# Time-major sample tokens, four state groups, another order of TensorE, and two w_in low parts on VectorE

## The edit

Sample columns lie time by time (16 times of 8 streams), so a tap reads 128 contiguous columns. Histories are loaded in that order by three transfers instead of two. The states are turned in four groups (pool sample, pool prompt, conv sample, conv prompt) into one staging tile and stored with five transfers instead of eighteen; the 14 kept rows of the sample convolution state go from memory to memory. `make_lo` of the last two w_in tiles moves from GpSimd to VectorE between taps. TensorE does all four `mix` first, issues 6 warm-up products instead of 16, and turns the first block back after the first part of w_out; the turns of the other two blocks come in the middle of `w_out(0, 1)`. On VectorE the pooling low parts come after 15 pairs of taps, ahead of the first block's moments.

```diff
-STATES = [(True, 0, 4), (True, 4, 4), (True, 0, 0), (False, 0, 3), (False, 3, 3), (False, 6, 2), (False, 0, 0)]
-NST, NPST = len(STATES), 3
+STATES = [(True, True), (True, False), (False, True), (False, False)]
+NST, NPST = len(STATES), 2
...
         def c_sample(c, off, n):
-            return cext(c)[:, CHIST + SEQ:].rearrange("p (s t) -> p s t", t=CSEG)[:, :, off:off + n]
+            o = CHIST + SEQ + off * NSEQ
+            return cext(c)[:, o:o + n * NSEQ]
...
+            def keep_history(l):
+                sp.dma_start(a["new_conv_sample"][l][:, 0:CHIST - DSEQ, :], a["state_conv"][l][:, DSEQ:, :])\
+                  .then_inc(S["st_stored"], 16)
...
 # ScalarE
                 for g in range(NCB):
                     act.wait_ge(S["z_done"], 4 * l + g + 1)
-                    if g == 3:
-                        normalize(0)
                     act.activation(a_hi[:, (4 + g) * TOK:(5 + g) * TOK], ps[:, Z_BANK[g], 0:TOK], ACT.Copy,
...
+                normalize(0)
                 gain_silu(0)
...
 # VectorE
-                conv(l, (0, True, 10, TAPS), (0, False, 10, TAPS))
+                conv(l, (0, True, 10, 20), (0, False, 10, 20))
+                make_lo(dve, WIN_SLOT[l][4], GEN_WIN[l][WIN_SLOT[l][4]])
+                conv(l, (0, True, 20, TAPS), (0, False, 20, TAPS))
+                make_lo(dve, WIN_SLOT[l][5], GEN_WIN[l][WIN_SLOT[l][5]])
                 conv(l, (1, True, 0, 25), (1, False, 0, 25))
...
-                two(0, 19)
-                moments(l, 0)
-                two(19, 2)
-                shift(l, 0)
+                two(0, 15)
                 for g in range(NCB):
                     dve.wait_ge(S["z_hi"], 4 * l + g + 1)
...
+                    if g < 2:
+                        two(15 + g, 1)
+                two(17, 1)
+                moments(l, 0)
+                two(18, 2)
+                shift(l, 0)
+                two(20, 4)
                 c_low(l, 0)
                 two(24, 3)
                 conv(l, (3, False, 27, TAPS))
...
 # TensorE
-                mix(0)
+                for g in range(NCB):
+                    mix(g)
                 turn_y(0)
-                mix(1)
-                mix(2)
-                mix(3)
                 pe.wait_ge(lo_ready[WOUT_SLOT[0]], GEN_WOUT[l][0] + 1)
-                warm_mixers(8)
-                turn_back(0)
-                warm_mixers(8)
+                warm_mixers(6)
 
                 for g in range(NCB):
                     pe.wait_ge(S["z_lo"], 4 * l + g + 1)
                 w_out(0, 0)
+                turn_back(0)
                 w_out(1, 0)
+                pe.wait_ge(S["c_lo"], NTB * l + 1)
+                w_out(0, 1, (0,))
                 turn_y(1)
                 turn_y(2)
-                pe.wait_ge(S["c_lo"], NTB * l + 1)
-                w_out(0, 1).then_inc(S["y_blk"], 1)
+                w_out(0, 1, (1,)).then_inc(S["y_blk"], 1)
                 turn_back(1)
                 turn_back(2)
...
 # GpSimd
             def load_history(l):
-                pool.dma_start(hist[0:120, 0:2 * CH].rearrange("p (g c) -> p g c", g=2),
-                               a["state_conv"][l].rearrange("(g s) t c -> (s t) g c", g=2))\
-                    .then_inc(S["hist_loaded"], 16)
-                pool.dma_start(hist[0:120, 2 * CH:3 * CH], a["state_pool"][l].rearrange("s t c -> (s t) c"))\
+                conv = a["state_conv"][l].rearrange("s (g t) c -> g t s c", g=2)
+                for g in range(2):
+                    pool.dma_start(hist[0:120, g * CH:(g + 1) * CH], conv[g]).then_inc(S["hist_loaded"], 16)
+                pool.dma_start(hist[0:120, 2 * CH:3 * CH], a["state_pool"][l].rearrange("s t c -> t s c"))\
                     .then_inc(S["hist_loaded"], 16)
...
-                for s in WIN_SLOT[l][2:]:
-                    if l == 0 and s == 5:
-                        pool.wait_ge(S["prm_ready"], 1)
+                for s in WIN_SLOT[l][2:4]:
                     make_lo(pool, s, GEN_WIN[l][s])
                 for s in range(2):
                     make_lo(pool, WOUT_SLOT[s], GEN_WOUT[l][s])
...
                 pool.wait_ge(S["st_turned"], NST * l + NPST)
-                pool.wait_ge(S["stp_stored0"], 16 * (l + 1) * pst_stores(0))
```

More of the change, by code:

```diff
@@ L50 @@
 WOUT_SLOT = [0, 1, 4, 5]
-STATES = [(True, 0, 4), (True, 4, 4), (True, 0, 0), (False, 0, 3), (False, 3, 3), (False, 6, 2), (False, 0, 0)]
-NST, NPST = len(STATES), 3
-ST_BANK = [5, 2, 5, 6, 7, 0, 1]
-PST_BUF = [0, 1, 1]
+STATES = [(True, True), (True, False), (False, True), (False, False)]
+NST, NPST = len(STATES), 2
+STATE_STORES = NST + 1
+ST_BANK = [5, 2, 6, 7]
 Z_BANK = [6, 7, 0, 1]
@@ L60 @@
 Y_BANK = [6, 4, 0]
-LN_BANK = [5, 3, 2]
+LN_BANK = [3, 2, 3]
 LOGIT_ORDER = [0, 1, 2]
@@ L64 @@
 PLACE = [TB_ORDER.index(tb) for tb in range(NTB)]
-def state_stores(i):
-    return max(STATES[i][2], 1)
-CST_STORES = sum(max(n, 1) for pooled, _, n in STATES if not pooled)
 CONV_STEPS = 2 * TAPS + NCB * TAPS
-def pst_stores(b):
-    return sum(state_stores(i) for i in range(NPST) if PST_BUF[i] == b)
 GEN_WIN = [[0] * 6, [7, 7, 7, 7, 8, 7]]
@@ L154, in build @@
         win_b = place("win_b", 271, offset=s0 + 4704)
-        stage_p = [place("stage_p0", CH, offset=s0 + 3584), place("stage_p1", CH, offset=s0)]
-        stage_c = place("stage_c", 4 * CH, offset=at["raw"] + 2 * TILE * 4)
         y_cols = place("y_cols", NCB * TOK, offset=at["a_lo"])
+        stage = place("stage", NST * CH, offset=at["raw"] + 2 * TILE * 4)
         prm_rows = place("prm_rows", 3 * P, offset=at["w_lo"] + 5 * TILE * 4)
@@ L232, in c_sample @@
         def c_sample(c, off, n):
-            return cext(c)[:, CHIST + SEQ:].rearrange("p (s t) -> p s t", t=CSEG)[:, :, off:off + n]
+            o = CHIST + SEQ + off * NSEQ
+            return cext(c)[:, o:o + n * NSEQ]
         def p_sample(g, off, n):
-            return pext(g)[:, PHIST + SEQ:].rearrange("p (s t) -> p s t", t=PSEG)[:, :, off:off + n]
-        def streams(ap):
-            return ap.rearrange("p (s t) -> p s t", t=DSEQ)
+            o = PHIST + SEQ + off * NSEQ
+            return pext(g)[:, o:o + n * NSEQ]
         def sample_psum(c):
@@ L259, in state_rows, with stage_of @@
         def state_rows(i):
-            pooled, _, n = STATES[i]
-            rows, seg = (PHIST, PSEG) if pooled else (CHIST, CSEG)
-            return rows + seg * max(n - 1, 0)
+            pooled, sample = STATES[i]
+            return P if sample else PHIST if pooled else CHIST
         def state_cols(i, c):
-            pooled, s, n = STATES[i]
+            pooled, sample = STATES[i]
+            if sample:
+                return p_sample(c, PHIST, DSEQ) if pooled else c_sample(c, CHIST, DSEQ)
             e = pext(c) if pooled else cext(c)
-            hist_n, seg = (PHIST, PSEG) if pooled else (CHIST, CSEG)
-            o = SEQ if n == 0 else hist_n + SEQ + s * seg + DSEQ
-            return e[:, o:o + state_rows(i)]
+            return e[:, SEQ:SEQ + state_rows(i)]
+        def stage_of(i):
+            return stage[0:state_rows(i), i * CH:(i + 1) * CH]
         S = {n: sem(n) for n in (
@@ L284, in build @@
             "hist_loaded hist_turned hist_ready ext_zeroed "
-            "st_turned st_copied stp_stored0 stp_stored1 stc_stored "
+            "st_turned st_copied st_stored "
             "conv_step conv_a_done diag_ready pe_conv_done y_ready "
@@ L556, in store @@
             def store(l, i):
-                pooled, s0_, n = STATES[i]
+                pooled, sample = STATES[i]
+                kind, hist_n = ("pool", PHIST) if pooled else ("conv", CHIST)
                 sp.wait_ge(S["st_copied"], NST * l + i + 1)
[L559 to L566, removed]
+                if not sample:
+                    sp.dma_start(a[f"new_{kind}_prompt"][l][0], stage_of(i)).then_inc(S["st_stored"], 16)
+                    return
+                new = min(hist_n, DSEQ)
+                dst = a[f"new_{kind}_sample"][l].rearrange("s t c -> t s c")[hist_n - new:]
+                sp.dma_start(dst, stage_of(i)[(DSEQ - new) * NSEQ:, :]).then_inc(S["st_stored"], 16)
+            def keep_history(l):
+                sp.dma_start(a["new_conv_sample"][l][:, 0:CHIST - DSEQ, :], a["state_conv"][l][:, DSEQ:, :])\
+                  .then_inc(S["st_stored"], 16)
             xp = a["x_prompt"][0].rearrange("(t p) d -> t p d", p=P)
-            rows = [xp[0], xp[1], a["x_sample"].rearrange("s t d -> (s t) d")]
+            rows = [xp[0], xp[1], a["x_sample"].rearrange("s t d -> t s d")]
             for tb in TB_ORDER:
@@ L591, in _ @@
                     store(l, i)
-                sp.wait_ge(S["stc_stored"], 16 * CST_STORES * (l + 1))
+                keep_history(l)
+                sp.wait_ge(S["st_stored"], 16 * STATE_STORES * (l + 1))
                 if l == 0:
@@ L749, in _ @@
                     act.wait_ge(S["hist_turned"], NCB * l + c + 1)
```

(58 more changed lines are left out.)

## The computation

```python
def conv_group(a_hist, a_new, conv_w, conv_b, ln_g, ln_b):
    ext = jnp.concatenate([a_hist, a_new], axis=1)            # 30 rows of history
    y = depthwise_conv(ext, conv_w)                           # 31 taps
    y = jax.nn.silu(layer_norm(y + conv_b, ln_g, ln_b))
    return y, ext[:, -30:]                                    # new conv state

def pool_group(p_hist, p_new, pos0, pool_w, pool_scale):
    ext = jnp.concatenate([p_hist, p_new], axis=1)            # 15 rows of history
    d = window_means(ext, (2, 4, 8, 16)) - p_new              # one window for each of 4 groups
    z = jnp.einsum('blgc,gcd->blgd', d, pool_w)
    return z * pool_scale, ext[:, -15:]                       # new pool state

def mixer_layer(x, ...):
    u = rms_norm(x, norm_g) @ w_in
    a = u[..., :512] * jax.nn.sigmoid(u[..., 512:1024])
    c, new_conv = conv_group(conv_hist, a, ...)
    z, new_pool = pool_group(pool_hist, u[..., 1024:], ...)
    return x + concat([c, z]) @ w_out, new_conv, new_pool
```

## Where the time went without the edit

| | us |
|---|---|
| median of 3 runs | 1312.28 (1312.21 to 1314.02) |
| profiled execution, its own time | 1312.55 |
| its span | 1310.4 |
| PE busy | 1281.8 (98%) |
| DVE busy | 989.2 (75%) |
| ACT busy | 804.1 (61%) |
| POOL busy | 181.8 (14%) |
| mean granted TensorE clock | 0.997 of full speed |

### Its profile

The page is one execution under the profiler, slowest core; times in us unless marked ns, Lnnn a source line. Parts: engine busy times, 40 slices in busy tenths (PEclk is TensorE's granted clock), DMA queues, the critical chain, the costliest instruction groups (busy, mean ns, idle before and its releaser), DMA issues.

```text
span 1310.4 us, 15790 instructions
## 1 busy us (share of the span) xinstructions
PE 1281.8 (98%) x6218; PEld 1083.2 (83%) x6219; DVE 989.2 (75%) x1048; ACT 804.1 (61%) x822; POOL 181.8 (14%) x179
## 2 busy tenths in 40 slices
PE   7999999999999999999999999999999999999996
PEld 7988888888888998887788888888888888888884
DVE  5995533333334996779988889889888888888895
ACT  5673433322224576467777777777777777777772
POOL 3781200000001874300000000000000000000120
PEclk9999999999999999999999999999999999999998
DMA  9335796334242127499999999999999999999991
GB/s 305 118 104 196 300 409 205 129 128 128 96 142 74 66 70 238 152 403 389 392 396 387 394 396 387 388 383 382 390 367 391 389 376 388 382 372 375 387 383 53
DMA packets 180704, 373.73 MB, mean 285 GB/s; under 512 B 7172, under 2 KB 60868, under 8 KB 180630
## 3 DMA queue, kind: packets, MB, share of 16 engines
q1 hardware_dynamic: 169062, 336.31, 70.6%
q0 software_dynamic: 9344, 34.26, 6.9%
q10 hardware_dynamic: 2224, 2.18, 0.5%
HBM read 345.89 MB, written 26.82 MB: 284 GB/s over the span
## 4 chain that ended last, share of the span: by engine, by line
PE 79%; DVE 13%; DMA 4%; ACT 2%; issue 1%; POOL 0%; SPq 0%; DVEq 0%; ACTq 0%
PE ps L354 25%; PE ps L356 25%; PE ps L355 25%; DVE ps L1039 8%; DVE w_lo L331 3%; DMA raw<-in_moe_w_down 2%; PE ps L1605 1%; DMA raw<-in_moe_w_gate 1%; ACT w_hi L683 1%; DMA hist<-in_state_pool 1%; PE ps L1556 1%; DMA ext<-in_norm_mix 0%; PE ps L1637 0%; PE ps L1513 0%; DVE x L1137 0%
## 5 line engine op out<-in xcount | busy, mean ns | idle before, releaser
L331 DVE TENSOR_TENSOR w_lo<-raw,w_hi 128x2048 fp32r<-128x2048 f32 x300 | 685.4, 2290 | 121.6 <-ACT w_hi L683 77.1
L683 ACT ACTIVATE w_hi<-raw 128x2048 fp32r<-128x2048 f32 x264 | 505.9, 1918 | 147.0 <-PE ps L356 128.4
L354 PE MATMUL ps<-w_hi,xT_hi 128*128 128x512 f32 x704 | 279.8, 397 | 0.5 <-DVE xT_lo L1120 0.5
L356 PE MATMUL ps<-w_hi,xT_lo 128*128 128x512 f32 x704 | 274.9, 390 | 0.0
L355 PE MATMUL ps<-w_lo,xT_hi 128*128 128x512 f32 x704 | 274.2, 389 | 0.0
L356 PEld LDWEIGHTS ps<-w_hi,xT_lo 128*128 128x128 f32 x704 | 132.1, 188 | 28.7
L354 PEld LDWEIGHTS ps<-w_hi,xT_hi 128*128 128x128 f32 x704 | 132.2, 188 | 26.5 <-DVE xT_lo L1120 0.7
L355 PEld LDWEIGHTS ps<-w_lo,xT_hi 128*128 128x128 f32 x704 | 132.4, 188 | 26.1
L354 PE MATMUL ps<-w_hi,a_hi 128*128 128x512 f32 x360 | 141.4, 393 | 0.0
L356 PE MATMUL ps<-w_hi,a_lo 128*128 128x512 f32 x360 | 140.3, 390 | 0.0
L355 PE MATMUL ps<-w_lo,a_hi 128*128 128x512 f32 x360 | 140.1, 389 | 0.0
(11 more groups left out here) (208 smaller groups left out, 1521.3 us busy)
## 6 DMA issues: line engine op xcount, KB each, us to landing
raw<-in_moe_w_down SPq DMA_DIRECT2D x88, 1024.0 KB, 7.8
raw<-in_moe_w_gate SPq DMA_DIRECT2D x80, 1024.0 KB, 7.9
raw<-in_moe_w_up SPq DMA_DIRECT2D x80, 1024.0 KB, 7.6
x_rows<-ext POOLq DMA_DIRECT2D x6, 2048.0 KB, 25.2
raw<-in_w_in SPq DMA_DIRECT2D x11, 1024.0 KB, 7.7
raw<-in_dense_w_gate SPq DMA_DIRECT2D x11, 1024.0 KB, 5.6
raw<-in_dense_w_up SPq DMA_DIRECT2D x11, 1024.0 KB, 5.5
raw<-in_dense_w_down SPq DMA_DIRECT2D x11, 1024.0 KB, 5.7
```

The source lines that it names most:

```text
L331: dve.tensor_tensor(slot(w_lo, s), slot(raw, s), slot(w_hi, s).bitcast(F32), ALU.subtract)\
L354: pe.matmul(out, lh, rh, start=start, stop=False)
L356: return pe.matmul(out, ll, rh, start=False, stop=stop)
L683: act.activation(slot(w_hi, s), slot(raw, s), ACT.Copy).then_inc(hi_ready[s], 1)
```

## A guess before measuring

VectorE was taken to set the time until w_out starts, TensorE behind it; +1.3 us per layer, 2.6 us in all, plus perhaps 0.5 us for the history transfer, gave 1315.2 us, 8 times in 10 between 1310.5 and 1319.0.

## Measured

Change in run time: +0.79%.

The changed kernel takes 1323.09 us (median of 4 runs, 1322.78 to 1324.62), the kernel before 1312.24 us in the same comparison: a ratio of 1.0079, 95% interval 1.0067 to 1.0091. It is slower by 10.85 us; 2.9 us had been forecast.

The account below looks back on a forecast made before the run.

Parts of the forecast that it names:

- The cost on VectorE: In VectorE's tap stretch before w_out: two w_in low parts at 2.29 us each add 4.6 us per layer.
- Time-major taps give nothing: VectorE's sample taps: the strided 128-column tap (348 ns) already pays no extra, so contiguous columns were expected to save nothing.
- The new order gives back 4.4 us before w_out: VectorE before w_out: eight fewer taps (3.2 us) and later first-block moments (about 1.2 us); w_out starts about 0.2 us later.
- TensorE behind w_out, +1.1 us per layer: TensorE after w_out starts: 0.45 us for the first turn back between products, 0.65 us waiting for moments and normalizations.
- The forecast wait: TensorE behind w_out: 0.65 us per layer waiting for block moments and normalizations that too little work covers.
- The third history transfer, +0.5 us: Layer 0, where TensorE waits for the history loads: one more transfer adds perhaps 0.5 us, once.
- The sign: Whole kernel: slower, forecast 1315.2 us; chance of slower by over 0.2% 0.48, within 0.2% 0.34, faster 0.18.

Follow-up runs that it names:

- the kernel whose loads were unchanged: The kernel before with only the low parts of the last two w_in tiles moved to VectorE: 1328.27 us, a ratio of 1.0119.

## Afterwards

### Why the prediction was wrong

The main cause: two low parts of w_in tiles were put on VectorE, in the stretch where VectorE sets the start of the output projection w_out, and the first of them takes 5.05 us instead of 2.29 because GpSimd makes a low part at the same moment. With the two put back on GpSimd, and all else as changed, the kernel took 1311.36 us instead of 1323.09.

**The cost on VectorE: mis-sized.** The prediction charged two low parts at 2.29 us each, "+4.6 us of VectorE per layer", from rows in which VectorE's low parts ran while GpSimd made none. They measured 5.05 + 2.28 = 7.3 us. When GpSimd's low parts were made to wait for VectorE's, and nothing else was changed, the first fell to 2.29 us and the kernel to 1318.74 us. The 2.8 us per layer that this step missed are the larger part of the miss: 4.35 us of the 7.9 between the forecast and the measured time. The row of GpSimd's own low parts in the kernel before, 4.6 us each in the stretch where the new work was to go, could have raised the question. The Trainium skill states it as a rule (SBUF — State Buffer, Who interferes with whom): a VectorE instruction with two inputs in SBUF contends with a GpSimd instruction that reads SBUF. The trace agrees: a low part reads `raw` and `w_hi`, both in SBUF, and met it. A tap reads one tensor from SBUF and one from PSUM, and did not: 42 taps (of 128 and 256 columns by turns) took 13.75 us mostly beside GpSimd's low parts in the kernel before, 0.33 us each, and 20 of them took 6.60 us, also 0.33 each, in the changed one, three quarters of that without a GpSimd low part beside them.

**Time-major taps give nothing: right.** A sample tap takes 349 ns over contiguous columns and took 348 over strided ones, as the slope between 128 and 256 columns had said.

**The new order gives back 4.4 us before w_out: right.** With fewer taps and the first block's moments moved behind the pooling low parts, VectorE was to be done 4.4 us sooner. With the low parts back on GpSimd w_out started 4.12 us earlier than before the change, counted from VectorE's gating of the second channel group, which falls at the same point of each mixer; with them on VectorE but never beside GpSimd's it started where it did before (58.12 us against 58.13), where the prediction had 0.2 us later.

**TensorE behind w_out, +1.1 us per layer: low.** The prediction added 0.45 us for a turn back that falls between products and 0.65 us of waiting for the normalizations. From the start of w_out to the end of the mixer the changed kernel lost 1.9 us in layer 1. The turn back took 0.35 us. The forecast wait did not come in layer 1: the normalizations ended at 523.91 us, just before the turns back that need them (524.03). In its place w_out waited 0.66 us for a low part of GpSimd, which now stands behind the later moments of the first block; the prediction did not follow that engine's order. The same wait of 0.66 us stands in the kernel with the low parts back on GpSimd, so it belongs to the new order. What makes up the rest of the 1.9 us stays open.

**What the prediction left out: TensorE's clock.** VectorE's longer stretch leaves TensorE idle, 4.98 us in layer 1 until the third channel group is gated, and the 62 products behind that gap took 9.99 us, with a granted clock of 0.54 in their first 7 us, instead of about 7.1 us at 1.00. This made z, the pooling half of w_out's input, late by 1.12 us. The gap is a consequence of VectorE's delay: with the low parts back on GpSimd, TensorE did not wait there and the 62 products took 7.08 us, in both layers. With the gating moved forward the wait came back in front of w_out (8.86 us, then a clock of 0.50), and the kernel took 1326.54 us. The Trainium skill describes the same (TensorE: Matmul & The Clock Gate, What's actually happening): the half rate is the default state, and activity lifts it. The trace agrees, with 0.54 and 0.50 behind these two gaps. The products took 1.6 to 2.9 us longer where the clock fell; what of that reaches the kernel's time depends on the place. With the low parts never beside GpSimd's, 32 warm-up products instead of 6 held the clock at 1.00 in front of w_out in layer 1, and the kernel took 1317.90 us instead of 1318.74, a difference within the noise.

**What is left of the miss.** With the two engines' low parts kept from running at once, the kernel was still 3.5 us above the forecast. In its trace layer 1 lost 3.06 us where 1.3 had been forecast, 1.6 of it the slower first part of w_out after 3.54 us without work; layer 0 lost 1.58 us; and the program started 1.42 us later, where 0.5 had been put. The forecast's own terms add up to 3.1 us, so to 1315.4 us and not 1315.2, which changes nothing here.

**The third history transfer, +0.5 us: not settled.** No row had priced it. The program's start was 0.6 to 2.2 us later in all six other kernels than in the one profile of the kernel before, but also in the kernel whose loads were unchanged (+2.18 us), so that no run tells the loads from the spread between executions.

The sign was right, since w_out's start did hang on VectorE; the range, up to 1319.0 us, left no room for a low part that takes twice its time.

### What to carry to other kernels

Before moving work between VectorE and GpSimd, look at what the other engine does in the stretch where it will land: a duration read where the neighbour was quiet need not hold beside it, and here a start shifted by some microseconds was worth 4.35 us. Undo one part and do one part alone before judging a change of many parts: here one part cost 16.2 us by itself, the rest of the change made up for 5.2 us of that, and neither shows in the total. Removing a wait of TensorE, which was not what held up w_out here, only moved the wait, and the place mattered, since the work right behind a long gap ran at the lower clock: 2.9 us lost in the products ahead of z delayed w_out by 1.1 us, while 2 us lost in the first part of w_out itself made that part end 2 us later.

### What the runs showed of the hardware

Two subtractions of 128x2048 on VectorE and GpSimd, both with two inputs in SBUF, did not share their time but seem to have taken turns. GpSimd's first, started 1.7 us ahead, took its usual 4.62 us. VectorE's grew by 2.76 us (5.05 against 2.29), about what was left of GpSimd's (452.9 - 450.02 = 2.9 us), and GpSimd's second by 2.0 us (6.66 against 4.6). The overlap itself was tested by taking it away; that they take turns is read from these times, and every meeting of the two in these runs had the same head start.

How the granted clock came out behind a gap of TensorE was not settled by the length of the gap alone. In the first 5 us of work behind it the clock was 1.00 after 1.94 us (w_out of the changed kernel, both layers) and 0.66 after the same 1.94 us (w_out in layer 0 with the low parts back on GpSimd). After 2.2 to 2.3 us, in front of the diagonal products, it was 1.00 in one layer and 0.66 in the other of the kernel in which the two engines' low parts never met (62 products in 7.16 and 8.79 us). After 3.54 us it was 0.66, after 4.98 us 0.50, and after 8.86 us 0.56. A figure between 0.50 and 1.00 is a mean over stretches at the two levels, 1.2 and 2.4 GHz: in the second of these cases the products of w_out started 0.23 us apart, then from 92.7 to 96.1 us 0.4 us apart, then 0.23 us again.
